# Splitting the 256 prompt positions of a hybrid decoder step unevenly over four cores

**Trace summary.** The page is one execution under the profiler, slowest core; times in us unless marked ns, Lnnn a source line. Parts: engine busy times, 40 slices in busy tenths (PEclk is TensorE's granted clock), DMA queues, the critical chain, the costliest instruction groups (busy, mean ns, idle before and its releaser), DMA issues. The chain is left out here.

```text
span 1017.0 us, 17688 instructions; the slowest of 8 cores (937.2 to 1017.0 us)
## 1 busy us (share of the span) xinstructions
PE 977.4 (96%) x7238; PEld 853.7 (84%) x7238; DVE 561.4 (55%) x881; ACT 529.8 (52%) x930; POOL 582.8 (57%) x242
## 2 busy tenths in 40 slices
PE   5999999999999999999999999999988999998997
PEld 5999998998999899999999999899876567766442
DVE  6782485268517752864386348626886452545300
ACT  6555566555646554655555555655684333345310
POOL 0677775876677767766785777577654335411000
PEclk9999999999999999999999999999999999999999
DMA  8256554655365445454575456455773999546281
GB/s 288 90 191 211 185 188 136 218 177 177 129 237 175 148 147 194 164 183 130 176 184 175 143 184 185 138 173 182 171 216 109 322 362 365 217 193 200 115 326 69
DMA packets 36885, 192.52 MB, mean 189 GB/s; under 512 B 6256, under 2 KB 7472, under 8 KB 16064
## 3 DMA queue, kind: packets, MB, share of 16 engines
q1 hardware_dynamic: 36800, 191.34, 56.4%
HBM read 187.93 MB, written 3.39 MB: 188 GB/s over the span
## 5 line engine op out<-in xcount | busy, mean ns | idle before, releaser
L549 POOL TENSOR_TENSOR p_w_lo<-p_raw,p_w_hi 128x1024 fp32r<-128x1024 f32 x214 | 525.1, 2476 | 250.9 <-ACT p_w_hi L687 222.5
L103 PE MATMUL bank<-p_h_hi,p_w_hi 128*128 128x272 f32 x1280 | 377.3, 295 | 13.2 <-DVE p_w_lo L284 11.5
L105 PE MATMUL bank<-p_h_hi,p_w_lo 128*128 128x272 f32 x1280 | 372.3, 291 | 0.0
L104 PE MATMUL bank<-p_h_lo,p_w_hi 128*128 128x272 f32 x1280 | 370.1, 289 | 0.0
L687 ACT ACTIVATE p_w_hi<-p_raw 128x1024 fp32r<-128x1024 f32 x214 | 214.5, 1050 | 223.9 <-PE bank L105 188.6
L103 PEld LDWEIGHTS bank<-p_h_hi,p_w_hi 128*128 128x128 f32 x1280 | 242.7, 190 | 14.7 <-DVE p_w_lo L284 11.5
L104 PEld LDWEIGHTS bank<-p_h_lo,p_w_hi 128*128 128x128 f32 x1280 | 243.3, 190 | 0.3
L105 PEld LDWEIGHTS bank<-p_h_hi,p_w_lo 128*128 128x128 f32 x1280 | 242.7, 190 | 0.0
L856 DVE SCALAR_TENSOR_TENSOR p_cacc<-p_cbuf,p_conv_w,p_cacc 128x272 f32<-128x272 f32 x144 | 156.2, 1085 | 18.1 <-ACT p_cacc L696 14.7
L103 PE MATMUL bank<-p_y_hi,p_w_hi 128*128 128x272 f32 x448 | 131.7, 294 | 3.1 <-DVE p_x L849 3.1
L105 PE MATMUL bank<-p_y_hi,p_w_lo 128*128 128x272 f32 x448 | 129.1, 288 | 0.0
(11 more groups left out here) (250 smaller groups left out, 1206.4 us busy)
## 6 DMA issues: line engine op xcount, KB each, us to landing
p_raw<-in_a_units SPq DMA_DIRECT2D x111, 1024.0 KB, 5.4
t_slab<-in_b_w_in SPq DMA_DIRECT2D x20, 1024.0 KB, 15.9
t_slab<-in_b_w_out SPq DMA_DIRECT2D x16, 1024.0 KB, 7.4
p_cumb<-cum_rows SPq DMA_DIRECT2D x30, 272.0 KB, 5.8
t_slab<-in_q_units SPq DMA_DIRECT2D x6, 1024.0 KB, 7.0
p_raw<-in_kva_units SPq DMA_DIRECT2D x5, 1024.0 KB, 13.0
p_raw<-in_uk_units SPq DMA_DIRECT2D x4, 1024.0 KB, 6.4
t_w_uv<-in_w_uv SPq DMA_DIRECT2D x4, 1024.0 KB, 8.1
```

The lines of the kernel that those rows point to most:

```text
L103: nc.tensor.matmul(out, a[0], b[0], start=start, stop=False)
L104: nc.tensor.matmul(out, a[0], b[1], start=False, stop=False)
L105: return nc.tensor.matmul(out, a[1], b[0], start=False, stop=stop)
L549: nc.gpsimd.tensor_tensor(w_lo[u % 2][:, c], raw[u % 2][:, c], w_hi[u % 2][:, c].bitcast(F32), ALU.subtract).then_inc(lo_done, 1)
```

**Old kernel.**

| what | value |
|---|---|
| time, median of 3 (lowest, highest) | 1018.43 us (1017.11, 1018.79) |
| profiled execution, its own time | 1019.04 us |
| its span, core 0 | 1017.0 us |
| spans of cores 0 to 7 | 1017.0, 947.2, 1014.5, 965.1, 1014.0, 937.2, 1014.0, 952.4 us |
| granted TensorE clock, even / odd cores | 0.994 to 0.997 / 0.810 to 0.824 |
| core 0: PE, DVE, ACT, POOL busy | 96%, 55%, 52%, 57% |
| GpSimd, low part of half a unit (line 549) | 214 times, 2476 ns each |
| loads of scan-layer units | 111 of 1 MB |
| HBM read, core 0 | 187.93 MB, 188 GB/s over the span |

**Task.**

```python
xp = jnp.concatenate([meta_tokens, x_prompt], 1)      # 272 positions, D_MODEL 2048
h = rmsnorm(x, norm_g); proj = h @ w_in               # 2048 x 10304
xbc, conv_new = causal_conv(xbc, conv_prev, conv_w, conv_b)
y_seg, s = ssd_chunk_scan(xs, dt, A, Bm, Cm, s, chunk)
x = x + y @ w_out                                     # 4096 x 2048
kv = rmsnorm(x, kv_norm) @ w_kv_a                     # 512 latents, 64 roped
kn = einsum('kl,lhd->khd', kv[..., :512], w_uk)       # keys of 16 heads
q = rmsnorm(rmsnorm(x, norm_g) @ w_in)[:512] @ w_q    # 16 heads x 192
p = softmax(where(kpos <= qpos, scores, -inf)); o = (p @ rows) @ w_uv
x = x + (o * silu(gate)) @ w_out                      # only 256 prompt rows
```

**Change tried.** The 256 queries and the positions behind them are split unevenly, as a program for each of three kinds of part:

- part a (core 0): 272 positions, the last 32 queries
- part b (cores 4 and 6): 240 positions, 64 queries each (176 to 239 and 112 to 175)
- part c (core 2): 144 positions, the first 96 queries, as three subsets of 32

With 32 queries, four column groups fill the array's 128 columns in place of two, and there are four sets of heads in place of eight. Part c keeps the high and low halves of its activations side by side, so that the high weights stream both at once (288 columns) and the low weights the high half (144); VectorE adds the two halves of the result. It has three raw buffers for the units in place of two. Its queries are done in a stage of their own, in which the three subsets share each slab. The odd cores' program stays.

```diff
-SLICES = 4
-Q = SEQ // SLICES
-PAIRED_HEADS = MLA_HEADS // 2
...
+class Part:
+    def __init__(self, name, tok, q, first, subs=1, wide=False):
+        self.name, self.TOK, self.Q, self.first, self.subs, self.wide = name, tok, q, first, subs, wide
+        self.RAWS = 3 if wide else 2
+        self.WHOLE, self.REST = tok // P, tok % P
+        self.NT = self.WHOLE + 1
+        self.TILE_AT = tuple(P * t for t in range(self.NT)) + (tok,)
+        self.TILE_N = (P,) * self.WHOLE + (self.REST,)
+        self.PAIR_AT = tuple(sum(tok - P * i for i in range(t)) for t in range(self.NT + 1))
+        self.PAIR_N = self.PAIR_AT[self.NT]
+        self.FULL, self.LEFT = slice(0, self.PAIR_AT[self.WHOLE]), slice(self.PAIR_AT[self.WHOLE], self.PAIR_N)
+        self.WAYS = P // q
+        self.SETS = MLA_HEADS // self.WAYS
+        self.Y_COLS = D_MODEL // self.WAYS
+LAST_PART = Part("a", ALL_TOK, 32, ALL_TOK - 32)
+MIDDLE_PART = Part("b", ALL_TOK - 32, 64, None)
+FIRST_PART = Part("c", P + N_META, 32, N_META, subs=3, wide=True)
+PARTS = (LAST_PART, MIDDLE_PART, FIRST_PART)
...
+def dense3(nc, part, bank, a, b, both, start, stop):
+    if not part.wide:
+        return mm3(nc, bank[:, 0:part.TOK], a, b, start, stop)
+    sides = bank[:, 0:2 * part.TOK].rearrange("p (s t) -> p s t", s=2)
+    if not stop:
+        nc.tensor.matmul(sides, a[0], both, start=start, stop=False)
+    last = nc.tensor.matmul(bank[:, 0:part.TOK], a[1], b[0], start=False, stop=False)
+    return nc.tensor.matmul(sides, a[0], both, start=False, stop=True) if stop else last
...
+    if part.RAWS == 3:
+        m["raw2_at"] = s.at
+        put("raw2", [P, UNIT])
...
-                if u == 2:
+                if u == RAWS:
                     sp.wait_ge(entry.first_low, 2)
-                else:
-                    sp.wait_ge(lo_done, 2 * (u - 2))
-                sp.dma_start(raw[u % 2][:], d["a_units"][u]).then_inc(raw_in[u % 2], 16)
+                elif u > RAWS:
+                    sp.wait_ge(lo_done, 2 * (u - RAWS))
+                sp.dma_start(raw[u % RAWS][:], d["a_units"][u]).then_inc(raw_in[u % RAWS], 16)
...
-                    last = mm3(nc, DENSE[n % 2][:, 0:TOK], (w_hi[u % 2][:, c], w_lo[u % 2][:, c]),
-                               (m["h_hi"][:, j, :], m["h_lo"][:, j, :]), j == 0, j == KT - 1)
+                    both = m["h_both"][:, :, j, :] if part.wide else None
+                    last = dense3(nc, part, DENSE[n % 2], (w_hi[u % 2][:, c], w_lo[u % 2][:, c]),
+                                  (m["h_hi"][:, j, :], m["h_lo"][:, j, :]), both, j == 0, j == KT - 1)
...
+            def folded(bank, kind, g, k):
+                if not part.wide:
+                    return bank
+                if in_at[kind, g, k]:
+                    dve.wait_ge(in_out, in_at[kind, g, k])
+                v(nc.vector.tensor_copy(m["fold"][:], bank[:, TOK:2 * TOK]))
+                v(nc.vector.tensor_tensor(m["fold"][:], m["fold"][:], bank[:, 0:TOK], ALU.add))
+                return m["fold"]
...
+                for c in range(CHUNKS if kind == "gate" else 0):
+                    for g in range(WAYS):
+                        at = g * Y_COLS + c * 512
...
+                def one(g, c):
+                    n = WAYS * j + g
                     i = O0 + n
                     slab_wait(pe, i)
-                    for half in range(2):
-                        at = half * 1024 + c * 512
-                        ins = nc.tensor.matmul(YB[c][group(half), :], m["ogT"][:, j, group(g)], slab[i % RING_N][:, at:at + 512], start=n == 0, stop=n == O_SLABS - 1)
+                    for cols in range(WAYS):
+                        at = cols * Y_COLS + c * 512
+                        ins = nc.tensor.matmul(YB[c][group(cols), :], m["ogT"][:, j, group(g)], slab[i % RING_N][:, at:at + 512], start=n == 0, stop=n == O_SLABS - 1)
                     return ins
-                if j < PAIRED_HEADS - 1:
-                    for g in range(2):
-                        part(g, 0)
-                        part(g, 1).then_inc(slab_used, 1)
+                if j < SETS - 1:
+                    for g in range(WAYS):
+                        for c in range(CHUNKS):
+                            last = one(g, c)
+                        last.then_inc(slab_used, 1)
                 else:
-                    for c in range(2):
-                        part(0, c)
-                        part(1, c).then_inc(y_done[c], 1)
+                    for c in range(CHUNKS):
+                        for g in range(WAYS):
+                            last = one(g, c)
+                        last.then_inc(y_done[c], 1)
...
+def queries_stage(nc, m, psum, d, slab_in, part):
+    TOK, REST, NT, WHOLE, TILE_AT, TILE_N = part.TOK, part.REST, part.NT, part.WHOLE, part.TILE_AT, part.TILE_N
+    Q, WAYS, SETS, SUBS = part.Q, part.WAYS, part.SETS, part.subs
+    ALL_SETS = SUBS * SETS
+    sem = lambda n: nc.alloc_semaphore(name=f"u_{part.name}_{n}")
+    slab_used, hb_done, rs_turned, rs_q_done = (sem(n) for n in ("slab_used", "hb_done", "rs_turned", "rs_q_done"))
...
+            def first_slab(i):
+                kind, k = FIRST_SLABS[i]
+                pe.wait_ge(hb_done, k + 1 if kind == "gate" else 4 * k + 4)
+                slab_wait(pe, i)
+                for s in range(SUBS):
+                    for a in range(4 if kind == "qa" else 0):
+                        for g in range(WAYS):
+                            at = a * LATENT + g * P
+                            last = nc.tensor.matmul(QA[s][group(g), 0:P], m["hb"][:, 4 * k + a, rows_of(s)], slab[i % RING_N][:, at:at + P], start=k == a == 0, stop=4 * k + a == KT - 1)
+                    for g in range(WAYS if kind == "gate" else 0):
+                        at = g * 512
+                        last = nc.tensor.matmul(GATE[s][group(g), :], m["hb"][:, k, rows_of(s)], slab[i % RING_N][:, at:at + 512], start=k == 0, stop=k == KT - 1)
+                last.then_inc(slab_used, 1)
+            def queries(n):
...
+            def outputs(j, g):
+                n = WAYS * j + g
+                slab_wait(pe, O0 + n)
+                for s in range(SUBS):
+                    for cols in range(WAYS):
+                        last = nc.tensor.matmul(YB[s][group(cols), :], m["ogT"][:, SETS * s + j, group(g)], slab[(O0 + n) % RING_N][:, cols * 512:(cols + 1) * 512], start=n == 0, stop=n == O_SLABS - 1)
+                last.then_inc(slab_used, 1)
...
-def prompt_program(nc, psum, d, ctx, first):
-    slab_in = [ctx.enter_context(nc.semaphore(f"p_slab_in{k}")) for k in range(RING_N)]
-    m = prompt_memory(nc)
-    d["cum"] = nc.dram_tensor("cum_rows", (HEADS, TOK), F32).ap()
+def prompt_program(nc, psum, d, slab_in, first, part):
+    m = prompt_memory(nc, part)
+    d[f"cum_{part.name}"] = nc.dram_tensor(f"cum_rows_{part.name}", (HEADS, part.TOK), F32).ap()
     with nc.cleanup_on_exit():
-        mamba_stage(nc, m, psum, d, slab_in)
+        mamba_stage(nc, m, psum, d, slab_in, part)
+    m = tail_memory(nc, m, part)
     with nc.cleanup_on_exit():
-        prompt_tail(nc, tail_memory(nc, m), psum, d, slab_in, first)
+        prompt_tail(nc, m, psum, d, slab_in, part, first if part.first is None else part.first)
+    if part.subs > 1:
+        with nc.cleanup_on_exit():
+            queries_stage(nc, m, psum, d, slab_in, part)
...
-        role = nc.values_load(d["role"][0:1, 0:1], min_val=PROMPT_CORE, max_val=SAMPLE_CORE)
-        first = nc.vector.value_load(d["first"][0:1, 0:1], min_val=N_META, max_val=TOK - Q)
-        with nc.If(role < SAMPLE_CORE):
-            prompt_program(nc, psum, d, ctx, first)
+        role = nc.values_load(d["role"][0:1, 0:1], min_val=0, max_val=SAMPLE_ROLE)
+        first = nc.vector.value_load(d["first"][0:1, 0:1], min_val=N_META, max_val=MIDDLE_PART.TOK - MIDDLE_PART.Q)
+        slab_in = [ctx.enter_context(nc.semaphore(f"p_slab_in{k}")) for k in range(RING_N)]
+        with nc.If(role < 1):
+            prompt_program(nc, psum, d, slab_in, first, PARTS[0])
         with nc.Else():
-            sample_program(nc, sample_memory(nc), psum, d, ctx)
+            with nc.If(role < 2):
+                prompt_program(nc, psum, d, slab_in, first, PARTS[1])
+            with nc.Else():
+                with nc.If(role < SAMPLE_ROLE):
+                    prompt_program(nc, psum, d, slab_in, first, PARTS[2])
+                with nc.Else():
+                    sample_program(nc, sample_memory(nc), psum, d, ctx)
...
+QUERIES = ((240, 32, 1), (16, 32, 3), (176, 64, 1), (112, 64, 1))
+PART_OF = (LAST_PART, FIRST_PART, MIDDLE_PART, MIDDLE_PART)
...
+        role = SAMPLE_ROLE if core % 2 else PARTS.index(PART_OF[core // 2])
```

More of the change, by code:

```diff
@@ L10 @@
 AX = mybir.AxisListType
-CORES, PROMPT_CORE, SAMPLE_CORE = 8, 0, 1
+CORES, SAMPLE_ROLE = 8, 3
 P = 128
@@ L183, in prompt_memory @@
     early = [s.at + k * SLAB * 4 for k in range(EARLY_SLABS)]
[L184 to L188, removed]
+    free = early[-1] + SLAB * 4
```

(77 more changed lines are left out.)

865 lines of the change are left out of this document (603 added, 262 removed).

**After the run.** New time over old: 1.038, so slower.

The kernel became slower: 1057.59 us median of 4 runs (1056.85 to 1060.47) against 1018.61 us (1017.11 to 1018.79), also of 4 runs, a ratio of 1.038 with a 95% interval of 1.036 to 1.040. In some executions, whatever the kernel, the cores of one die get a lower granted clock (in the fourth here cores 4 and 6 took 1034.6 and 1045.1 us), and the ratio is that of the others. The four prompt cores no longer end together.

A forecast was written before the change was run, and what follows sets the result against it. The slowest core, core 0, was to set the time: 1017 - 10 - 8 - 24 = 975 us, with cores 4 and 6 about 940, core 2 about 900 and the odd cores near 965. Prediction 977 us, range 962 to 994.

The forecast's parts named there:

- the first term of core 2: Core 2's scan stage with 144 positions: GpSimd's 4.95 us per unit binds, about 550 us for 111 units.
- These two terms: Core 2 after its scan stage: about 100 us of tail products, then a serial stage for 96 queries of 200 to 250.
- the forecast's 900: Core 2's end: about 550 us of scan, about 100 of tail products and 200 to 250 for 96 queries.
- The forecast of 77 us less: Cores 4 and 6, 240 columns: 5808 products, each 0.0133 us shorter, give 77 us, so about 940 us.
- 42 us less: Core 0's tail with 32 queries: 10, 8 and 24 us off 1017, giving 975 us; its scan stage does not move.
- the 10 us before 885 us: Core 0's tail up to 885 us: half the TensorE time, about 20 us, counted as 10 because DMA is full.
- 18 forecast: Core 0's tail up to the probabilities: 10 us from products up to 885 us and 8 from the block of heads.
- the 24 after them: Core 0 after the last head: four sets for eight halve probabilities-by-rows products and outputs; 24 us saved, slab loading considered.
- The nine output slabs: End of core 0: 1 MB slabs load only as earlier ones are released, 25 us at 361 GB/s, about what outputs lose.
- The rival I named: Cores 4 and 6: 240-column split products at plain f32 rate, 0.45 us each, about 2900 us; slower overall 0.13.
- The sample cores: Cores 1, 3, 5, 7: unchanged near 965 us, the floor; a little more contention could lift core 3.

**Why the prediction was wrong.**

I forecast 977 us, with core 0 (272 positions, 32 queries) as the last core at 975, cores 4 and 6 (240 positions, 64 queries) at 940 and core 2 (144 positions, 96 queries) at 900. Measured were 1057.59 us, and 993.8, 981 and 1056.6 us of span. The step that failed is the first term of core 2: its scan stage, priced at 550 us by GpSimd's busy time alone.

**The main cause.** Core 2's scan stage lasted 676 us, from 37 to 713, where the forecast had it end at 550. The forecast took GpSimd's 4.95 us a unit as the only limit. As a floor that term is right: with GpSimd kept as busy by fills of a scratch buffer, which read nothing, in place of seven eighths of its subtractions (these low weights were left out), the stage took 549 us and core 2 ended at 929.9. The 127 us between are what the forecast left out: GpSimd's subtractions, which read SBUF, hold the operations of VectorE whose inputs both lie in SBUF. The 37 us before the stage were not in the sum either. Three taps of the convolution took 6.26 us beside GpSimd and 1.18 us where it stood still. Held so, VectorE was busy 554 of 676 us, and TensorE waited 105 us for it. TensorE's granted clock was 0.90 in this stage and 0.98 with the fills, and its busy time for the same products 555 and 513 us. Why the clock was lower is not shown: with the subtractions cut in four TensorE stood still even longer (143 us against 121) and was granted 0.96. With the fills the whole kernel fell from 1057.6 to 991.0 us, the time of core 0, with core 2 no longer last. The Trainium skill, page "SBUF — State Buffer", section "Who interferes with whom", states this rule: a VectorE instruction with two SBUF inputs contends with a GpSimd instruction that reads SBUF, not with one that only writes it. The traces agree with both halves of it: the taps took 1280 ns on average with the subtractions and 372 with the fills.

**Why the kernel before did not show it.** There the decay products took 601 ns at the median and 605 at most, and the taps 502 at the median with a greatest of 2647: at least half of them were not held, and TensorE, busy 737 of 747 us in the scan stage, waited about 6 us for VectorE there. The page of before held the warning all the same: the product with the gate (L909, both inputs in SBUF) took 2054 ns a time, where an operation of the same size with one input in PSUM (L837) took 441.

```profile
L837 DVE TENSOR_TENSOR p_gate<-bank,p_rs 128x272 f32<-128x272 f32 x32 | 14.1, 441 | 152.4 <-PE bank L105 152.4
L909 DVE TENSOR_TENSOR p_y<-p_y,p_gate 128x272 f32<-128x272 f32 x32 | 65.2, 2054 | 0.6
```

The forecast had no term for VectorE, which was busy 55% of the span. With 144 columns TensorE's part of one output block (16 weight blocks) shrinks from 6.0 to 3.9 us (48 products of 0.125, 16 pairs of 0.245), while the held taps do not shrink (1085 ns on 272 columns, 1280 on 144), so VectorE is next in line. This order of the three engines is argued from the rows; that the hold is the cause is shown by the runs.

**The wide layout** (per weight block one product of 288 columns and one of 144) was no item of the forecast's sum. It adds a fold of two operations per bank to VectorE and turns the gate product into one that reads SBUF alone (1752 ns; other operations of this size with one input in PSUM took 304). With the fold left out core 2 ended 27 us earlier, at 1029.4 us: a real but minor term. It pays for itself: with three products of 144 columns in place of the wide pair core 2 took 1162.5 us and more.

**Core 2's other stages.** I forecast about 100 us for the last output group, the latents and the heads and 200 to 250 for the 96 queries; they took 119 and 225. These two terms were about right, so the 157 us by which core 2 passed the forecast's 900 come from the scan stage and its start: with the fills in place of the subtractions core 2 ended at 929.9 us and the kernel at 991.0.

**Cores 4 and 6.** The forecast of 77 us less was for TensorE's products, and these did get shorter as said, from 0.125 to 0.11 us: TensorE was busy 71 us less in core 4's scan stage (666 against 737 us). But the stage fell only from 747 to 725 us, since TensorE's idle time there rose from 10 to 59 us, and VectorE ended 45 us of its waits (17.3, 14.2 and 13.6 in three groups); a tap took 1345 ns on 240 columns against 1084 on 272, a decay product 1308 against 601. With the fills in place of GpSimd's subtractions core 4 ended at 925.7 us, 55 less, so the hold works here too. But it is not the length of the taps alone: with an eighth of the subtractions, and one of a scratch buffer of 1.72 us behind each, the taps took 949 ns and the decay products 567, and core 4 ended at 915.9 us. Which held operation costs the time there stays open.

**Core 0.** I forecast 42 us less, and 23 came (27 to 37 in the other three executions, which ended core 0 at 980.5 to 990.0 us). Of the 10 us before 885 us at most 3 came: TensorE had free time (33.7 of 40 us busy from 800 to 840), but the DMA engines were full there (366 GB/s), and the units were issued within 6 us of their former moments, the last one 3 us earlier. Up to the first turn of the probabilities core 0 was 10 us ahead, of 18 forecast. Of the 24 after them 13 came: from the first turn of the probabilities to the end it is 62.8 us (931.0 to 993.8) where it was 76.1. The nine output slabs took 26 us from the first release to the landing of the last (957 to 983 us), about the 25 I had priced, with a wait of 17.5 us at the end of the chain. What did not get shorter is the attention ahead of them, from the first turn to the issue of the first of these slabs: it took 26 us as before (931.0 to 957.0; 940.9 to 966.8). There are four products of probabilities and rows in place of eight, but four stood ahead of this point before as well, so nothing was halved there. Besides, two of the four took 3.78 and 3.71 us where they had taken 1.91, the first at a granted clock of 0.50 against 1.00.

**The rival I named** for a slower kernel, split products of fewer columns falling to the rate of the plain f32 ones (0.45 us for 240 columns), did not happen: products of 240 and even of 144 columns took 0.11 us. The kernel was slower by a mechanism that I had not named.

**The sample cores** ended between 943 and 960 us and did not matter, as forecast.

**What to carry to other kernels.**

When a change makes the bounding engine's part smaller, ask of every other engine whether its operations shrink with it. One that is held by a neighbour does not, and its mean duration against that of the same shape elsewhere (2054 against 441 ns) shows it before the change. A stage's floor from one engine's busy sum is a floor only: look at how the engines between it and TensorE are coupled. In a split over cores, the part with the least columns runs into other limits than the rest, so its time is not scaled from theirs.

**What the hardware showed that I had not expected.**

- GpSimd operations that only write SBUF (fills of 1050 columns, 976 ns) left VectorE's taps at 372 ns; subtractions that read SBUF made them 805 ns (1717 ns long) or 1280 (2423 ns long), and 730 beside pieces of 770 ns.
- In a row of products of one width, each with a weight load of 128 columns, 240 and 144 columns both take 0.11 us at full clock, 272 take 0.125. The Trainium skill, page "TensorE: Matmul & The Clock Gate", section "LDWEIGHTS (loading the stationary operand)", gives the columns of the weights divided by 1.2 as the load's nanoseconds; for 128 that is an estimate of 107. The distance of 0.11 us is near it; the load's own record lasts 0.19 us, overlapping the products.
- Behind a 288-column product the 144-column one took 0.07 us. The pair took 0.245 us, two distances of 0.11 and about 0.02 more.
- Neither TensorE's busy share nor its pauses told its granted clock. In the same stage of core 2 it was busy 82% and got 0.90, 79% (GpSimd's subtractions cut in four) and got 0.96, 97% (an eighth of them) and got 1.00, and 98% (three narrow products) and got 0.89. Why core 2 took 1162 to 1284 us in different executions of that last kernel stays open.
